# Gated attention in row pairs, ScalarE and VectorE queues reordered at three places, one sum in another bank, four more weight slots

### Which function is being tuned?

```
S_t = diag(exp(gk_t)) S_{t-1} + k_t^T v_t ;  o_t = q_t S_t
```

### What was edited?

It has six parts. The fourth high piece of gg goes ahead of the Ln in ScalarE's list. The scores of the gated attention come at four places instead of eight, all in key group 4, at each two of either row half in turn, and its outputs are regrouped: four matmuls of 128 rows, then four of 64 rows with the halves in turn. The second output sum moves from bank 2 to bank 0, behind the turned mix tile. High parts of the last two pieces of mq1 and of mv1 move from VectorE to ScalarE. The lists of VectorE and ScalarE between wo0 and the turned queries get another order, with the query halves copied out between the splits of mv1. Four raw slots more are planned: two (at 144 and 188) exist from wo0 on and serve mo0 and mo1 alone, two (at 148 and 152) are open from mq0 instead of mo0 on; the sum of raw slots rises from 25 to 27.

```diff
--- before.py
+++ after.py
@@ -98,11 +98,12 @@
 
 
 KEYS_DONE = FIRST["ks"] + 3
-EXT = [(KEYS_DONE, 6, 4), (FIRST["wo0"], 4, 2), (FIRST["mo0"], 6, 4)]
+EXT = [(KEYS_DONE, 6, 4), (FIRST["wo0"], 6, 2), (FIRST["mq0"], 2, 0), (FIRST["mo0"], 4, 4)]
 WO0, WO = range(FIRST["wo0"], FIRST["wo0"] + 4), range(FIRST["wo0"], FIRST["wo1"] + 4)
-RAW_AT = [0 + 4 * s for s in range(9)] + [120, 124, 92, 192, 104, 108] + [68 + 4 * s for s in range(4)] + [148 + 4 * s for s in range(6)]
+MO = range(FIRST["mo0"], FIRST["mo1"] + 4)
+RAW_AT = [0 + 4 * s for s in range(9)] + [120, 124, 92, 192, 104, 108] + [68 + 4 * s for s in range(4)] + [144, 188] + [148 + 4 * s for s in range(6)]
 HI_AT = [36 + 4 * s for s in range(8)] + [128, 200.125, 96, 100] + [84, 88] + [96, 100, 132, 136]
-RAW_SLOT = slots(9, [(a, r) for a, r, _ in EXT], {13: WO0, 14: WO0})
+RAW_SLOT = slots(9, [(a, r) for a, r, _ in EXT], {13: WO0, 14: WO0, 19: MO, 20: MO})
 HI_SLOT = slots(8, [(a, h) for a, _, h in EXT], {10: WO, 11: WO})
 
 
@@ -111,7 +112,7 @@
     hi, lo = [], []
     for name, count in PANELS:
         for j in range(count):
-            hi.append("dve" if name == "mv0" and j < 2 or name in ("vs", "mq1", "mv1") and j >= 2 else "act")
+            hi.append("dve" if name == "mv0" and j < 2 or name == "vs" and j >= 2 else "act")
             lo.append("dve")
     return hi, lo
 
@@ -138,9 +139,9 @@
     if _g == 5:
         GROUPS += [("go0", 7), ("go1", 4)]
 GROUPS += [(f"z{u}", (2, 0)[u % 2]) for u in range(UNITS)] + [(f"aT{u}", 3 + u % 2) for u in range(UNITS)]
-GROUPS += [("o0", 1), ("o1", 5), ("osum0", 2), ("osum1", 2)]
+GROUPS += [("o0", 1), ("o1", 5), ("osum0", 2)]
 GROUPS += [(f"mem{g}", 6 + g % 2) for g in range(6)]
-GROUPS += [("mixT0", 0), ("wo0", 2), ("wo1", 3), ("x2T0", 0), ("kh0", 6), ("kh1", 7), ("kh2", 4), ("kh3", 5),
+GROUPS += [("mixT0", 0), ("osum1", 0), ("wo0", 2), ("wo1", 3), ("x2T0", 0), ("kh0", 6), ("kh1", 7), ("kh2", 4), ("kh3", 5),
            ("x2T1", 1), ("mq0", 2), ("mq1", 3), ("qT0", 6), ("mem6", 4), ("qT1", 7), ("sc0", 0), ("sc1", 1), ("mem7", 5),
            ("pT0", 2), ("pT1", 3), ("ov0", 6), ("ov1", 7), ("mo0", 2), ("mo1", 3), ("x3T0", 0), ("x3T1", 1)]
 GROUPS += [(f"gu{c}", 4 + c % 3) for c in range(NCH)] + [(f"hT{c}", c % 2) for c in range(NCH)] + [("dn0", 2), ("dn1", 3)]
@@ -677,41 +678,49 @@
             def gla_scores(a, b):
 
                 for n in range(a, b):
-                    r, pr, sub = n // (2 * NSUB), n // NSUB % 2, n % NSUB
+                    pr, sub = n // NSUB, n % NSUB
                     if n == 0:
                         pe.wait_ge(gm_ready, 1)
-                    if n % (2 * NSUB) == 0:
-                        wait_bank(pe, f"ga{r}")
-                    rows, c = slice(64 * r, 64 * r + 64), slice(pr * P + sub * SUB, pr * P + (sub + 1) * SUB)
-                    ins = pe.matmul(bank(f"ga{r}")[:, c], kx[rows, pr, sub, :], qx[rows, 0, pr, sub * SUB:(sub + 1) * SUB], start=True,
-                                    stop=True)
-                    if n % (2 * NSUB) == 2 * NSUB - 1:
-                        ins.then_inc(full(f"ga{r}"), 1)
+                        wait_bank(pe, "ga0")
+                        wait_bank(pe, "ga1")
+                    c = slice(pr * P + sub * SUB, pr * P + (sub + 1) * SUB)
+                    for r in range(2):
+                        rows = slice(64 * r, 64 * r + 64)
+                        ins = pe.matmul(bank(f"ga{r}")[:, c], kx[rows, pr, sub, :], qx[rows, 0, pr, sub * SUB:(sub + 1) * SUB], start=True,
+                                        stop=True)
+                        if n == 2 * NSUB - 1:
+                            ins.then_inc(full(f"ga{r}"), 1)
 
             def gla_outputs():
+
                 wait_evacuated(pe, "ga1")
                 wait_evacuated(pe, "ga0")
                 wait_evacuated(pe, "S")
                 wait_evacuated(pe, "vg")
-                for r in range(2):
-                    g = f"go{r}"
-                    wait_bank(pe, g)
-                    rows = slice(64 * r, 64 * r + 64)
-                    for pr in range(2):
+                wait_bank(pe, "go0")
+                wait_bank(pe, "go1")
+
+                def dst(r, pr):
+                    return bank(f"go{r}")[:, pr * GDV:(pr + 1) * GDV]
+
+                for pr in range(2):
+                    for r in range(2):
                         h = 2 * pr + r
-                        dst = bank(g)[:, pr * GDV:(pr + 1) * GDV]
-                        pe.matmul(dst, at_sb[:, r, pr, :], vgo[:, h * GDV:(h + 1) * GDV], start=pr == 0, stop=False, skip_group_check=True)
-                        ins = pe.matmul(dst, qx[rows, 1, pr, :], state[rows, pr, :], start=False, stop=True, skip_group_check=True)
-                    ins.then_inc(full(g), 1)
+                        pe.matmul(dst(r, pr), at_sb[:, r, pr, :], vgo[:, h * GDV:(h + 1) * GDV], start=pr == 0, stop=False, skip_group_check=True)
+                for pr in range(2):
+                    for r in range(2):
+                        rows = slice(64 * r, 64 * r + 64)
+                        ins = pe.matmul(dst(r, pr), qx[rows, 1, pr, :], state[rows, pr, :], start=False, stop=True, skip_group_check=True)
+                        if pr == 1:
+                            ins.then_inc(full(f"go{r}"), 1)
 
 
 
             for g in range(3, 8):
                 for k in range(KT):
                     key_group(g, [k])
-                    if (g, k // 4) in ((4, 1), (5, 0)):
-                        n = (g - 4) * KT + k - 4
-                        gla_scores(2 * n, 2 * n + 2)
+                    if g == 4 and k in (4, 5, 6, 7):
+                        gla_scores(2 * (k - 4), 2 * (k - 4) + 2)
                 if g == 5:
                     gla_outputs()
 
@@ -982,10 +991,9 @@
             st.mark(act.activation(gt[:], pre[:], ACT.Abs))
             st.settle()
             st.mark(act.activation(gt[:], gt[:], ACT.Exp, scale=-1.0))
-            high("gg", 2, 1)
+            high("gg", 2)
             st.settle()
             act.activation(gt[:], gt[:], ACT.Ln, bias=1.0).then_inc(log_ready, 1)
-            high("gg", 3)
             value_tile(2)
             value_tile(3)
             high("qs", 0, 2)
@@ -1161,7 +1169,7 @@
             outputs_high(1)
             memory_out(5)
             keys_scaled(1)
-            high("mq0", 0, 1)
+            high("mq0")
 
             def sum_of_squares(n, sums, squared):
 
@@ -1171,15 +1179,15 @@
             wait_evacuated(act, "wo0")
             sum_of_squares(0, x2s, x2_sq)
             turned_high("x2", 0)
-            high("mq0", 1)
+            high("mq1", 0, 2)
             wait_evacuated(act, "wo1")
             act.wait_ge(x2_sq, 1)
             sum_of_squares(1, x2s, x2_sq)
             turned_high("x2", 1)
-            high("mq1", 0, 2)
+            high("mq1", 2)
             act.wait_ge(x2_ss, 1)
             inverse_root(r2, x2ln, x2s[:, 2:3], 1.0 / D, r2_ready)
-            high("mv1", 0, 2)
+            high("mv1")
             for q in range(4):
                 wait_full(act, f"kh{q}")
                 act.wait_ge(kcomb_ready, 1)
@@ -1530,30 +1538,33 @@
                 c = slice(n * HALF, (n + 1) * HALF)
                 dve.tensor_tensor(xres[:, c], xres[:, c], bank(group), ALU.add).then_inc(freed(group), 1)
 
+            def query_half(n):
+                wait_full(dve, f"mq{n}")
+                dve.tensor_copy(q_sb[:, n * HALF:(n + 1) * HALF], bank(f"mq{n}")).then_inc(freed(f"mq{n}"), 1)
+
+            low("mq0", 0, 1)
             dve.wait_ge(xres_landed, 16)
             residual("wo0", 0)
-            low("mq0", 0, 1)
+            low("mq0", 1, 2)
             turned_scaled("x2", 0)
+            low("mq0", 3)
+            residual("wo1", 1)
             turned_low("x2", 0)
-            residual("wo1", 1)
-            low("mq0", 1, 1)
             turned_scaled("x2", 1)
+            low("mq1", 0, 1)
+            turned_low("x2", 1)
             dve.wait_ge(x2_sq, 2)
             dve.tensor_tensor(x2s[:, 2:3], x2s[:, 0:1], x2s[:, 1:2], ALU.add).then_inc(x2_ss, 1)
-            turned_low("x2", 1)
-            low("mq0", 2)
-            low("mq1")
-            low("mv1", 0, 2)
+            low("mq1", 1)
             dve.wait_ge(r2_ready, 1)
             st.mark(dve.tensor_tensor(r2sq, r2, r2, ALU.mult))
-            for n in range(2):
-                wait_full(dve, f"mq{n}")
-                dve.tensor_copy(q_sb[:, n * HALF:(n + 1) * HALF], bank(f"mq{n}")).then_inc(freed(f"mq{n}"), 1)
-            low("mv1", 2, 1)
+            query_half(0)
+            low("mv1", 0, 3)
+            query_half(1)
+            low("mv1", 3)
             dve.wait_ge(q_sq, 4)
             st.settle()
             dve.tensor_scalar(qss, qss, r2sq, None, ALU.mult).then_inc(rq_arg, 1)
-            low("mv1", 3)
             dve.wait_ge(rq_ln, 1)
             dve.tensor_scalar(rq, qln, r2, None, ALU.mult).then_inc(rq_ready, 1)
             low("mo0", 0, 3)
```

### What did one profiled run look like?

One profiled execution on the slowest core, in us unless ns is written; L12 is line 12 of the kernel. 1 busy time (PEld: TensorE's weight loads), 2 busy tenths in 40 slices (PEclk: granted clock), 3 DMA queues, 4 the chain that ended last, 5 costly groups with the idle time before them and its releaser, 6 DMA issues.

```text
span 402.0 us, 5729 instructions; the slowest of 8 cores (399.6 to 402.0 us)
## 1 busy us (share of the span) xinstructions
PE 389.8 (97%) x2096; PEld 321.0 (80%) x2096; DVE 270.4 (67%) x343; ACT 253.6 (63%) x400; POOL 2.4 (1%) x15
## 2 busy tenths in 40 slices
PE   7998998999999999999999998998999999999996
PEld 7997876888999797777676776877888888888885
DVE  1666137853822554626999964599488999999874
ACT  4557696577721305026688899576586998777771
POOL 2000000000000000000000000000000000000000
PEclk9999999999999999999999999999999999999999
DMA  7996936366833050048943315999459999999961
GB/s 205 287 327 196 286 126 185 130 208 181 238 106 124 35 155 3 2 157 249 317 169 104 106 54 164 307 337 339 142 195 291 335 342 345 320 311 339 342 232 52
DMA packets 24282, 83.86 MB, mean 209 GB/s; under 512 B 2832, under 2 KB 4160, under 8 KB 24128
## 3 DMA queue, kind: packets, MB, share of 16 engines
q1 hardware_dynamic: 24256, 83.51, 64.4%
HBM read 82.97 MB, written 0.52 MB: 208 GB/s over the span
## 4 chain that ended last, share of the span: by engine, by line
PE 80%; DMA 6%; SPq 5%; DVE 4%; ACT 3%; issue 2%; DVEq 0%; ACTq 0%
PE ps_all L483 23%; PE ps_all L485 22%; PE ps_all L484 22%; DMA xn<-x_n 6%; PE ps_all L518 4%; PE ps_all L730 2%; DVE wlo L1277 2%; PE ps_all L757 2%; SPq L422 2%; SPq L426 1%; PE ps_all L686 1%; SPq L401 1%; ACT whi L926 1%; PE ps_all L859 1%; ACT xn L931 1%
## 5 line engine op out<-in xcount | busy, mean ns | idle before, releaser
L1277 DVE TENSOR_TENSOR wlo<-raw,whi 128x1024 fp32r<-128x1024 f32 x128 | 150.3, 1220 | 30.7 <-ACT whi L926 30.2
L926 ACT ACTIVATE whi<-raw 128x1024 fp32r<-128x1024 f32 x120 | 120.2, 1056 | 8.9 <-DMA raw<-weights 8.6
L483 PE MATMUL ps_all<-whi,hTb_hi 128*128 128x512 f32 x104 | 41.1, 395 | 0.7 <-ACT whi L926 0.6
L485 PE MATMUL ps_all<-wlo,hTb_hi 128*128 128x512 f32 x104 | 40.6, 390 | 0.0
L484 PE MATMUL ps_all<-whi,hTb_lo 128*128 128x512 f32 x104 | 40.6, 390 | 0.0
L483 PE MATMUL ps_all<-whi,xhi 128*128 128x512 f32 (+1 forms) x96 | 37.0, 386 | 2.4 <-DVE kgt L1294 1.3
L485 PE MATMUL ps_all<-wlo,xhi 128*128 128x512 f32 (+1 forms) x96 | 36.6, 381 | 0.0
L484 PE MATMUL ps_all<-whi,xlo 128*128 128x512 f32 (+1 forms) x96 | 36.5, 381 | 0.0
L483 PE MATMUL ps_all<-whi,mhi 128*128 128x512 f32 x64 | 27.2, 425 | 0.0
L483 PE MATMUL ps_all<-xhi,whi 128*128 128x512 f32 x64 | 26.0, 406 | 0.0
L485 PE MATMUL ps_all<-wlo,mhi 128*128 128x512 f32 x64 | 25.1, 392 | 0.0
(11 more groups left out here) (222 smaller groups left out, 754.6 us busy)
## 6 DMA issues: line engine op xcount, KB each, us to landing
raw<-weights SPq DMA_DIRECT2D x128, 512.0 KB, 12.1
xn<-x_n SPq DMA_DIRECT2D x15, 512.0 KB, 5.6
xraw<-x_t SPq DMA_DIRECT2D x7, 512.0 KB, 9.9
kgraw<-w_kg SPq DMA_DIRECT2D x8, 136.0 KB, 9.5
xn<-mem_n SPq DMA_DIRECT2D x2, 512.0 KB, 7.6
mraw<-mem_t SPq DMA_DIRECT2D x1, 1024.0 KB, 6.0
xraw<-x_t SPq DMA_DIRECT2D x2, 256.0 KB, 3.8
xres<-x_n SPq DMA_DIRECT2D x1, 512.0 KB, 4.7
```

Of the source, the lines that this page charges most:

```text
L483: pe.matmul(dst, s_hi, m_hi, start=first, stop=False, skip_group_check=True)
L485: return pe.matmul(dst, s_hi, m_lo, start=False, stop=last, skip_group_check=True)
L926: act.activation(w_hi_of(p)[:], raw[RAW_SLOT[p][0]][:], ACT.Identity).then_inc(hi_made["act"], 1)
L1277: dve.tensor_tensor(w_lo_of(p)[:], raw[RAW_SLOT[p][0]][:], w_hi_of(p)[:].bitcast(F32), ALU.subtract).then_inc(lo_made["dve"], 1)
```

### What were the times without the change?

| | before |
|---|---|
| median of 3 runs | 403.81 us (403.57 to 403.85) |
| profiled execution | 403.99 us |
| span of its slowest core (core 4) | 402.0 us |
| spans of the 8 cores | 399.6 to 402.0 us |
| granted TensorE clock, by core | 0.998 to 1.000 |
| busy: TensorE, weight loads, VectorE, ScalarE | 389.8, 321.0, 270.4, 253.6 us |
| DMA | 83.86 MB, mean 209 GB/s |

### What did the forecast say?

TensorE, busy 389.8 of 402.0 us, was taken as the bound. Gains of 1.30, 3.04, 1.62, 1.30, 2.41 and 0 sum to 9.67 us: 394.3 from the profiled 403.99, 394.1 from the median 403.81; range 392.7 to 397.2.

### Did it help?

New time over old: 0.978, so faster.

The changed kernel takes 394.90 us (median of four executions, 394.47 to 395.19; 395.12 us with the fifth, which took 443.38), the kernel before took 403.81 us beside it: a ratio of 0.978, with an interval of 0.9764 to 0.9795. The forecast was 394.1 us with a range of 392.7 to 397.2.

What follows compares the result with a forecast made beforehand.

Steps and rivals of the forecast that it cites:

- 1 gg: Fourth gg piece: TensorE's wait goes when the high part moves ahead of the Ln; gain 1.30 us, bounds 0 to 1.30.
- 2 scores: Gated attention scores: four insertions instead of eight at 0.76 us each, halves side by side; gain 3.04 us, 1.28 without overlap.
- 3 outputs: Gated attention outputs: regrouped matmuls, fewer shape changes, 3.22 to 1.60 us; gain 1.62 us, 1.18 without overlap.
- 4 output sum: Second output sum in bank 0: wo0 no longer waits for ScalarE's read; gain 1.30 us, bounds 0 and 1.30.
- 5 wo, mq: From mq0 to the turned queries: new order removes stalls, TensorE turns queries without a wait; gain 2.41 us, bounds 0 and 2.41.
- 6 slots: Four more raw slots: earlier issue fills the empty DMA stretch with the other 3.7 us; taken as 0, bounds -3.7 to 0.
- the one without overlap: Gated attention scores and outputs: row halves don't overlap, terms 2 and 3 shrink by 2.2 us, 396.3 us; chance 0.15.
- the moved query stall: Query copy: thin cover or key scalings behind four more pieces take up to all of 2.41 us, 396.5 us; chance 0.12.
- ScalarE's queue: Last mv1 pieces before the key scalings: a late landing makes ScalarE the bound, slower than before past 279; chance 0.04.
- the stream as a bound: Weight stream sets the end because it can't give the 3.7 us: 397.8 us; chance 0.05.

Runs made afterwards that it cites:

- one-half kernel: Changed kernel with the same four score insertions of eight records, each of one row half alone (two lower, then two upper): 400.33 us, against the changed kernel's 394.9.
- blocks kernel: Changed kernel with the same four score insertions, but inside each both matmuls of the lower row half first, then both of the upper: 395.43 us.
- old slots: Changed kernel with the raw slots planned as before (25 instead of 27, none opened at mq0): 395.09 us.

### Why the prediction came out as it did

| part | predicted gain | before to after, at its place | lost when undone, at its place |
|---|---|---|---|
| 1 gg | 1.30 | 1.30 | 1.30 |
| 2 scores | 3.04 | 8 x 0.76 to 4 x 0.77: 3.00 | 4 x 0.77: 3.08 |
| 3 outputs | 1.62 | 1.59 | 1.60 |
| 4 output sum | 1.30 | 1.40 (from 2.06 to 0.66) | 1.40 |
| 5 wo, mq | 2.41 | 2.48 | 2.5 |
| 6 slots | 0 | not to be separated | 0 |
| sum | 9.67 | 9.77 | 9.88 |

The five gains add up, and none was taken back later: 10.1 us on the best cores' matmuls. The sizes came out because each was read from start to start at its place in the trace, and because no later wait of TensorE took a gain back. The forecast was 0.8 us too low all the same. It took start and end over from one profiled execution; between the two profiles the last store alone went against it by 1.35.

Part 2 took the right value, and its rows pointed to the right cause: the two halves run beside each other. Its price for the case without that, 4 x 0.44 = 1.76, is what the one-half kernel lost at full clock. That the halves stand in turn does not matter; the blocks kernel's insertion takes 0.58 us, too.

Part 4 expected wo0 0.45 us behind the second sum. It came after 0.24, with the next matmul 0.42 behind; the sum of both is what to read.

Part 5 was right in the order of VectorE's list, and counted a relief from casts that is worth at most 0.2 us. ScalarE's price was real and cost nothing, too: the key scalings start 7.57 us behind mq0 (260.08) where they started 5.67 behind it, and TensorE waits for none of them.

Part 6 is the step that failed. It said that 3.7 us had to be filled from the empty DMA stretch, or be lost. Without the slots the stretch stays partly empty and nothing is lost: the last stage takes 149.6 to 149.7 us with them and without. What it overlooked is that the old last six slots open when TensorE has used the first piece of mo0. That point moved ahead by ten us, as the rows of the old slots show, so the stream moved with TensorE and had nothing to gain on it. A share of 1.00 told that DMA was busy, not that TensorE waited on it.

Of the rivals, the one without overlap was ruled out by the one-half kernel, the moved query stall and ScalarE's queue by the list of waits, which names neither, and the stream as a bound by the kernel with the old slots.

### What carries over to other kernels?

Price a stall from start to start where it stands, then ask of every transfer whether its release moves along with the engine that waits for it, before counting it as a new bound. Small matmuls between large ones cost 0.33 us per visit here and 0.11 per record of the fuller row half, so gather them and give each visit both halves. Where a median over the slowest of eight cores moves by a microsecond through start and last store, judge a single step by its place in the trace.

### What did the hardware show unexpectedly?

- Insertions of one row half alone (about 1.0 us each) brought the granted clock to 0.50 on six of eight cores, for ten us on two of them, which lost up to 4.7 us more in the stage than the core that kept its clock (115.62 and 110.95). The same number of matmuls in both halves, even 1.90 us of them at a stretch, left it at 1.00, and so did shorter insertions of one half (0.56 us). Which of length and half decides is not shown.
- Records of the two row halves start together also where four records of the other half stand ahead in the program; those of one half follow each other by 0.11 us.
- The same last store of 128 KB takes 1.8 us or some 3 us to land, from core to core and kernel to kernel, without a cause that these runs show.
